# The backward gate chain of a fused DiT block: moving ScalarE's exponentials and logarithms within the order of the head loop

### What does this kernel compute?

```python
m = adaln(c, w_ada[l], b_ada[l])                       # silu(c) @ w_ada + b_ada
qd, kd, vd, qh, zf, zb, ih, gh = split_projection(modulate(h, sh1, sc1) @ w_in[l])
def hgrn_gates(z, lb):
    f = lb + (1.0 - lb) * jax.nn.sigmoid(z)
    return jnp.log(f), (1.0 - lb) * jax.nn.sigmoid(-z)
logf_f, k_f = hgrn_gates(zf, lbf)
logf_b, k_b = hgrn_gates(zb, lbb)                      # ZB in the kernel
```

### What was edited?

ScalarE's `gate_chain` for ZB leaves event 9 (stripe 4 of head h). It is done in the next head's last own chunk (number 5), behind that place's `split_hi`. It acts on heads 0 to 6; the last head's ZB chain stands elsewhere and stays. In the lists that say at which events VectorE does an `ada_sum`, and SyncE its load, the one of event 9 goes: in heads 1 to 6 to event 2, in head 0 to event 7. The totals stay.

```diff
-ADA_FIRST = (6, 7, 8, 9, 10, 11)
-ADA_HEAD = (0, 1, 3, 4, 5, 6, 7, 8, 9, 10, 11)
+ADA_FIRST = (6, 7, 7, 8, 10, 11)
+ADA_HEAD = (0, 1, 2, 3, 4, 5, 6, 7, 8, 10, 11)
...
                     if e == 8:
                         run_exp(h, 0)
-                    if e == 9:
-                        gate_chain(h, 1)
                     if e == 10:
                         own_copy(h + 1)
...
                         own_copy(0)
                         own_take(0)
                         rows_store()
+                    if h > 0 and c == OWN_CHUNKS - 1:
+                        gate_chain(h - 1, 1)
                     continue
```

### What does the profiler show before the change?

How to read it: one execution, slowest core, us unless ns; L and a number is a source line. 1 busy time by engine, 2 the same in 40 slices (tenths; PEclk the granted TensorE clock), 3 DMA queues, 4 the chain that set the end, 5 groups by cost and what they waited for, 6 DMA issues and landing times.

```text
span 1365.6 us, 14982 instructions; the slowest of 8 cores (1348.8 to 1365.6 us)
## 1 busy us (share of the span) xinstructions
PE 1121.7 (82%) x5262; PEld 855.2 (63%) x5262; DVE 1029.1 (75%) x1393; ACT 672.5 (49%) x840; POOL 71.7 (5%) x70
## 2 busy tenths in 40 slices
PE   3777888898989898989789997777589898778784
PEld 0222577787878787877677785655455665455463
DVE  4787556686768777774799757578889998778776
ACT  2776433434343434331454432245478777666662
POOL 0233300000000000000032000000100000000000
PEclk8988998999999999999999999869699999999986
DMA  9899655777877777775665699989599999999991
GB/s 271 281 330 332 206 154 176 226 214 224 233 221 222 226 218 227 220 218 125 183 155 128 146 287 267 296 265 333 175 330 320 326 335 332 327 323 337 332 328 74
DMA packets 91753, 338.82 MB, mean 248 GB/s; under 512 B 10512, under 2 KB 10976, under 8 KB 87584
## 3 DMA queue, kind: packets, MB, share of 16 engines
q1 hardware_dynamic: 88560, 329.64, 78.6%
q10 hardware_dynamic: 2720, 6.85, 1.6%
q0 software_dynamic: 400, 1.38, 0.3%
HBM read 337.27 MB, written 0.56 MB: 247 GB/s over the span
## 4 chain that ended last, share of the span: by engine, by line
PE 34%; DVE 26%; DMA 22%; issue 7%; ACT 7%; DVEq 3%; SPq 0%; POOL 0%; ACTq 0%; POOLq 0%
PE acc L743 20%; DVE w L1320 14%; DMA rawb<-wstream 10%; DMA adab<-wada_late 5%; ACT w L1020 4%; PE sc L882 3%; PE acc L942 3%; DMA raw<-wstream 3%; DVE adab L1644 2%; DMA adar<-wada_early 2%; DMA xst<-xc 2%; PE qb L761 1%; PE tb L800 1%; DMA raw<-wown 1%; DVE w L1402 1%
## 5 line engine op out<-in xcount | busy, mean ns | idle before, releaser
L743 PE MATMUL acc<-x,w 128*128 128x512 f32 (+1 forms) x1920 | 384.6, 360 | 42.3 <-DVE w L1320 40.2
L743 PEld LDWEIGHTS acc<-x,w 128*128 128x128 f32 x1920 | 319.4, 196 | 94.6 <-ACT w L1020 44.0
L1320 DVE TENSOR_TENSOR w<-rawb,w 128x1024 fp32r<-128x1024 f32 x266 | 312.5, 1221 | 53.6 <-ACT w L1020 52.3
L1020 ACT ACTIVATE w<-rawb 128x1024 fp32r<-128x1024 f32 x266 | 268.8, 1051 | 55.4 <-DMA rawb<-wstream 41.6
L1020 ACT ACTIVATE w<-raw 128x1024 fp32r<-128x1024 f32 (+1 forms) x146 | 151.6, 1049 | 261.8 <-PE acc L743 119.6
L1320 DVE TENSOR_TENSOR w<-raw,w 128x1024 fp32r<-128x1024 f32 (+1 forms) x146 | 176.4, 1217 | 112.9 <-ACT w L1020 112.8
L1644 DVE CUSTOM_DVE_ANT_0 adab<-adab,silrow 128x1024 f32<-128x1024 f32 x128 | 155.8, 1218 | 43.2 <-DMA adab<-wada_late 43.1
L987 PE MATMUL sc<-w,uhl 128*128 128x512 f32 x512 | 148.7, 432 | 23.6 <-DVE uhl L1817 9.9
L942 PE MATMUL acc<-w,fhl 128*128 128x512 f32 x512 | 144.9, 428 | 27.2 <-DVE w L1320 22.8
L987 PEld LDWEIGHTS sc<-w,uhl 128*128 128x128 f32 x512 | 97.3, 204 | 74.1 <-issue 34.5
L942 PEld LDWEIGHTS acc<-w,fhl 128*128 128x128 f32 x512 | 98.3, 204 | 67.6 <-ACT w L1020 28.0
(11 more groups left out here) (238 smaller groups left out, 1068.6 us busy)
## 6 DMA issues: line engine op xcount, KB each, us to landing
rawb<-wstream SPq DMA_DIRECT2D x266, 512.0 KB, 18.4
adab<-wada_late SPq DMA_DIRECT2D x128, 512.0 KB, 5.2
raw<-wstream SPq DMA_DIRECT2D x101, 512.0 KB, 6.1
adar<-wada_early SPq DMA_DIRECT2D x32, 1024.0 KB, 9.9
raw<-wown SPq DMA_DIRECT2D x41, 512.0 KB, 4.5
xst<-xc ACTq DMA_DIRECT2D x16, 384.0 KB, 9.7
xkf<-xt SPq DMA_DIRECT2D x14, 384.0 KB, 5.8
mrow<-rows SPq DMA_DIRECT2D x16, 256.0 KB, 4.9
```

The source lines that it names most:

```text
L743: ins = pe.matmul(bank[:, lo:hi], w2[slot_of(n)][:, w, kk * P:(kk + 1) * P], x2[:, CK * j + kk, lo // OWN:hi // OWN, x, :], start=j == 0 a ...
L1020: act.activation(whi(slot)[:, 0:width(n)], buf[:, 0:width(n)], ACT.Copy).then_inc(S["hi_ready"], 1)
L1320: tt(wlo(slot)[:, 0:w], raw_of(n)[0][:, 0:w], w2[slot].bitcast(f32)[:, 0, 0:w], ALU.subtract).then_inc(S["lo_ready"], 1)
```

### How fast was the old version?

| | us |
|---|---|
| median of three executions | 1384.91 |
| lowest and highest | 1374.08, 1394.31 |
| the profiled execution's own time | 1367.43 |
| its span, slowest core (core 2) | 1365.6 |
| the other cores' spans | 1348.8 to 1357.6 |
| busy in the span: TensorE, VectorE, ScalarE | 1121.7, 1029.1, 672.5 |

### What was predicted before the run?

TensorE was taken as the head loop's limit, except for one stop a head. Stops cost 8.4 us in each of seven heads, 59 in all; less 2.5 a head leaves 41, taken as 39: 1346 us, between 1329 and 1366.

### What happened to the run time?

Faster: a run takes 4.5% less time than it did.

| | before | after |
|---|---|---|
| median, all executions | 1382.74 us (4) | 1344.57 us (4) |
| lowest, highest | 1374.08, 1394.31 | 1317.43, 1375.02 |
| profiled execution, its span | 1367.43, 1365.6 | 1317.43, 1315.6 |
| mean over the cores: last ZB gate chain begins | 663.9 | 620.9 |
| mean over the cores: from there to the start of the feed-forward part's last matmul | 668.2 | 664.1 |

The ratio is 0.955, 95% interval 0.946 to 0.964: faster. The ratio rests on the two undisturbed executions after, 1317.43 and 1318.71 us; the median of 1344.57 us lies between them and two (1370.42 and 1375.02 us) in which one die had a granted clock of 0.80 to 0.85.

The account below looks back on a forecast made before the run.

Parts of the forecast that it names:

- That TensorE, but for one stop in each of seven heads, was the limit of the head loop, and that the chain made the stops: Head loop, ahead of stripe 5: ScalarE's gate chain delays the high part; about 5.7 us of waiting in each head.
- That each stop also cost slow matmuls: Stripe 5, behind each stop: granted clock 0.72, 48 matmuls take 11.22 us instead of 8.52; 2.7 us a head.
- That 2.5 us a head come back as new stops because VectorE is full: Behind stripe 5: VectorE is busy 13.61 of 14.70 us, so 2.5 us a head return as new short stops.
- the 59 us that the stops were said to cost: Ahead of and in stripe 5: wait plus slow clock, 8.4 us in each of seven heads, 59 us in all.
- That the moved sum helps the low part: Ahead of stripe 5's low part: without VectorE's sum it follows the clamp directly, at about 460 us instead of 463.84.
- That 39 us come off 1384.91 us, which gives 1346: Whole kernel: 5.9 us a head, 41 us over seven heads, taken as 39, gives 1346 us.
- The way to a slower time: Next head's second stripe: late low part stops TensorE 7 us, costing 9.7 for 8.4 saved; 1394 us, slower chance 0.03.

Follow-up runs that it names:

- the repeat: The kernel after, unchanged, measured again against the kernel before on the chip used for the parts: ratio 0.9695, 41.6 us faster.

### Why was the prediction right in its mechanism and wrong in its time?

**The main cause.** The gain comes from the order of two jobs on ScalarE. In each of seven heads the high part of stripe 5, the weight chunk that TensorE needs next, stood behind a gate chain of about 4 us, and TensorE stopped for 5 to 9 us. With only that chain moved behind the split, and VectorE's sums left in place, the kernel took 34.8 us less (27.4 to 42.0). With the sums moved as well it took 41.6 us less (32.9 to 50.5) when measured on the same chip, and 44.4 us less with head 0's sums left as they were.

**That TensorE, but for one stop in each of seven heads, was the limit of the head loop, and that the chain made the stops: right.** The stops ahead of stripe 5 fell from 39.5 to 7.2 us in all (mean of the cores), 32.3 us.

**That each stop also cost slow matmuls: right, but mis-sized.** The prediction took 2.7 us a head from one stripe at 11.22 us on one core. Over all seven heads and cores the 48 matmuls took 74.7 / 7 = 10.7 us, and 61.5 / 7 = 8.8 us after: 1.9 us a head, 13.2 us in all where 19 were counted. When matmuls whose result nobody reads filled the stops and stripe 5 still began as late, the kernel gained 10.5 us (6.3 to 14.7); that is the clock's share, measured nearly alone. The granted clock shows the same: before, in one stop and the stripe behind it, it was 0.50 (the lower level, 1.2 GHz) from 464.0 to 470.7 us, after TensorE had stood idle from 459.3; once the stop was gone, stripe 5 had 1.00 (2.4 GHz). The Trainium skill, "TensorE: Matmul & The Clock Gate", section "HAM oscillation — how this bites in real kernels", describes this pattern, in which a matmul loop that waits in every tile pays the return to full clock in every tile. The trace of before agrees: all seven stops of every core were over 5 us, and the stripe behind each took 9.8 to 11.5 us instead of 8.6 or 8.7.

**That 2.5 us a head come back as new stops because VectorE is full: too much.** The seven stops left are 7.2 us in all, and head 0 has 2.3 us more of stop ahead of its stripe 4 and 1.0 us of slower matmuls in it. That is about 1.5 us a head. Behind stripe 5, where VectorE was busy 14.94 of 15.80 us, only four waits of under 1 us arose, on three cores (0.4 us on the mean). Errors in two terms cancelled, which was luck: of the 59 us that the stops were said to cost, 39.5 + 13.2 = 53 were there to win, and 10.5 of them stayed or came back where 17.5 were put down. That leaves 32.3 + 13.2 - 3.3 = 42 us, where the prediction had 41 and took 39. The head loop ended 43.0 us sooner on the mean of the cores.

**That the moved sum helps the low part: right only together with the chain.** With only the sums moved the kernel took 7.4 us more (2.9 to 11.9). The seven stops stayed at 39.2 us, since VectorE sits idle ahead of the low part as long as the chain is not moved, and head 0 got the longer stop at stripe 4. With the chain moved, the sum between the clamp and the low part was next in line: moving it too took the seven stops from 15.2 to 8.6 us, and the head loop ended 6.6 us sooner. The kernels' times, 34.8 and 41.6 us under before, have intervals that overlap.

**That 39 us come off 1384.91 us, which gives 1346: the step that failed.** The term that was mis-sized is the time from which the saving was taken. The profiled execution of before took 1367.43 us, and this was on the table. The sum was worked out in a trace of 1367 us and taken off a median of three executions that was 17 us higher. In later executions the kernel before took 1358.98 to 1377.48 us, median 1364.46 (1365.56 on another chip). From there 42 us give 1322 us. The kernel after took 1317.43 and 1318.71 us in the executions that the ratio rests on and 1321.39 us (median) in the repeat, all three below the range (1329 to 1366). The forecast of 1346 us lies beside the median of all four executions, 1344.57, but beside none of the four themselves. Why the kernel before was 10 to 30 us slower in its first executions (1374.08 to 1394.31 us) is open: no granted clock was taken in them. They make the first ratio, 0.955 or 61.9 us, larger than that of the repeat, 0.9695 or 41.6 us.

**The way to a slower time**, a new stop of 7 us ahead of the next head's second stripe because VectorE falls behind, did not occur: no stop arose there on any core.

### What carries over to other kernels?

On an engine that runs in order, put what the bottleneck needs next ahead of what is only needed later: here a 4 us job, with a VectorE sum beside it, cost seven times 4.6 us of waiting and nearly 2 us of slow matmuls, and moving them took no work away. Price a repeated stop as the wait plus the slow stretch behind it, and take that price from all occurrences, not the one in the window that was opened. Before a saving in us is taken off a time, check that the time and the trace are of the same speed; if they differ, predict from the trace.

### What did the runs show of the hardware?

Behind stops of 0.5 to 1.1 us, stripe 5 (48 matmuls) took 8.6 to 8.7 us on every core; behind those of 5 us and more it took 9.8 to 11.5 us. At stops of 1.8 to 3.4 us both happened: in the kernel after one of 2.00 us was followed by 8.56 us, and one of 1.81 us by 10.24 us; with the chain alone moved, one of 3.37 us by 8.72 us. The price of a stop is thus a range, not a number: behind the stops of before, one occurrence can lie 0.8 us to either side of the mean of 10.7 us.

Matmuls whose result nobody reads made a kernel faster: 24 of them in each of seven stops (5.5 us each time) gave 10.5 us of 1364. Removing the stops gave four times as much.

In the window of a whole head after the change, TensorE was busy 56.19 of 57.00 us at a granted clock of 1.00. On the seven other cores it was busy 55.90 to 56.52 us in the same window, at 1.00 too.
